# Four down-weight buffers in the expert loop of a hybrid decoder layer

## The diff under test

There are four down-weight buffers in place of two. The two new ones take the first 4096 columns of the work area, so the token lists (`tokens4`, `put_l`, `put_a`, `absent` and its neighbours) move elsewhere. Down weights of entries 2 and 3 are loaded ahead of the loop; in the loop the down weights of entry i are loaded right behind its up weights. TensorE chooses the down buffer by the loop's register `h` and by `r`, so the down functions stand in both arms of a branch, and a semaphore increment follows their waits.

```diff
@@ -188,9 +188,9 @@
         dest = view(9856, NT, TOPK).bitcast(I32)
         at8, col8 = (view(9920 + 128 * j, NE) for j in range(2))
         total = [view(10136 + 64 * j, NE) for j in range(2)]
-        absent, other, code = view(6144, NE), view(6208, NE), view(6272, NT)
+        absent, other, code = view(6656, NE), view(6720, NE), view(6784, NT)
         absent8, absent_t = view(9216, NE, NT), view(8704, 2, HALF)[0:NE]
-        put_l, put_a = (view(5120 + 512 * j, NE * NT, 1) for j in range(2))
+        put_l, put_a = (view(at, NE * NT, 1) for at in (4096, 8192))
         chunk = view(10112, TOPK).bitcast(I32)
         whole8 = view(10120, TOPK).bitcast(I32)
         sum8 = view(10128, TOPK)
@@ -201,11 +201,11 @@
         DOWN_AT = 4 * UP_N
         assert 2 * UP_N == HT_N and DOWN_AT + 2 * DOWN_N == HT_N + RING_N
         w13 = [mem[:, UP_N * b:UP_N * (b + 1)].rearrange("p (w k f) -> p w k f", w=2, k=KD) for b in range(4)]
-        w2 = [mem[:, DOWN_AT + DOWN_N * b:DOWN_AT + DOWN_N * (b + 1)].rearrange("p (k n) -> p k n", k=FK) for b in range(2)]
+        w2 = [mem[:, DOWN_AT + DOWN_N * b:DOWN_AT + DOWN_N * (b + 1)].rearrange("p (k n) -> p k n", k=FK) for b in range(4)]
 
         lists = view(16384, NE * NT, 2)
         weights2 = view(24576, NE * NT)
-        tokens4 = view(0, 4, NE * NT)
+        tokens4 = view(4608, 4, NE * NT)
         xg = [[view(12288, D), view(13312, D)], [view(20480, D), view(9248, D)]]
         xgT = [view(14336, KD, 2 * P), view(25600, KD, 2 * P)]
         ob = [[view(18432, D), view(19456, D)], [view(7168, D), view(21504, D)]]
@@ -560,26 +560,22 @@
                 store_shared(i)
             sp.wait_ge(s_H, NT)
             load_up(2, 2)
+            load_down(2, 2)
+            load_down(3, 3)
             for i in range(6, NT):
                 store_shared(i)
             sp.wait_ge(s_tab, 1)
             with sp.Fori(1, NI // 4) as it:
-                with sp.If(tokens(sp, 4 * it - 2) > 0):
+                with sp.If(tokens(sp, 4 * it) > 0):
                     for q in range(4):
                         i = 4 * it + q
                         with sp.If(tokens(sp, i) > 0):
                             sp.wait_ge(e_hT[0], i - 2)
-                            load_up(expert_of(sp, i, NE - 1), q)
+                            e = expert_of(sp, i, NE - 1)
+                            load_up(e, q)
+                            sp.wait_ge(e_O[0], i - 2)
+                            load_down(e, q)
                         sp.nop()
-                        with sp.If(tokens(sp, i - 2) > 0):
-                            sp.wait_ge(e_O[0], i - 2)
-                            load_down(expert_of(sp, i - 2, NE - 1), q % 2)
-                        sp.nop()
-                sp.nop()
-            for m in (NI - 2, NI - 1):
-                with sp.If(tokens(sp, m) > 0):
-                    sp.wait_ge(e_O[0], m)
-                    load_down(expert_of(sp, m, NE - 1), m % 2)
                 sp.nop()
 
 
@@ -1479,48 +1475,49 @@
                     pe.nop()
                 pe.nop()
 
-            def down(j, p, half):
+            def down(j, p, b, half):
                 for k in range(FK):
-                    mm = t.matmul(bank(out_bank[j] + half), hidT[p][:, k, P * j:P * (j + 1)], w2[p][:, k, half * BW:(half + 1) * BW],
+                    mm = t.matmul(bank(out_bank[j] + half), hidT[p][:, k, P * j:P * (j + 1)], w2[b][:, k, half * BW:(half + 1) * BW],
                                   start=(k == 0), stop=(k == FK - 1))
                 return mm
 
-            def down_half(j, p, k):
+            def down_half(j, p, b, k):
                 for half in range(2):
                     mm = t.matmul(psum[HALF * half:HALF * (half + 1), out_bank[j] + half, :], hidT[p][:, k, P * j:P * j + HALF],
-                                  w2[p][:, k, half * BW:(half + 1) * BW], start=(k == 0), stop=(k == FK - 1))
+                                  w2[b][:, k, half * BW:(half + 1) * BW], start=(k == 0), stop=(k == FK - 1))
                 return mm
 
-            def down_second(n, p):
+            def down_second(n, p, b):
                 outs.wait(e_ob[1])
                 outs.up()
                 outs.wait(e_hc[1])
                 with pe.If(n > P + HALF):
-                    down(1, p, 0)
-                    down(1, p, 1).then_inc(e_O[1], 1)
+                    down(1, p, b, 0)
+                    down(1, p, b, 1).then_inc(e_O[1], 1)
                 with pe.Else():
-                    down_half(1, p, 0)
-                    down_half(1, p, 1).then_inc(e_O[1], 1)
+                    down_half(1, p, b, 0)
+                    down_half(1, p, b, 1).then_inc(e_O[1], 1)
                 pe.nop()
 
-            def downs_begin(n, p, loads, now):
-                pe.wait_ge(e_v[p], loads)
+            def downs_begin(n, p, b, loads, now):
+                pe.wait_ge(e_v[b], loads)
                 pe.wait_ge(e_ob[0], now)
                 pe.wait_ge(e_hc[0], now)
+                pe.sem_inc(e_go, 1)
                 with pe.If(n > HALF):
                     with pe.If(n > P):
-                        down_second(n, p)
+                        down_second(n, p, b)
                     pe.nop()
-                    down(0, p, 0)
+                    down(0, p, b, 0)
                 with pe.Else():
-                    down_half(0, p, 0)
+                    down_half(0, p, b, 0)
                 pe.nop()
 
-            def downs_end(n, p):
+            def downs_end(n, p, b):
                 with pe.If(n > HALF):
-                    down(0, p, 1).then_inc(e_O[0], 1)
+                    down(0, p, b, 1).then_inc(e_O[0], 1)
                 with pe.Else():
-                    down_half(0, p, 1).then_inc(e_O[0], 1)
+                    down_half(0, p, b, 1).then_inc(e_O[0], 1)
                 pe.nop()
 
             def turn_tile(j):
@@ -1573,13 +1570,21 @@
                     pe.reg_mov(n_now, tokens(pe, i + 1))
                 pe.nop()
                 with pe.If(pe.snap(n_last) > 0):
-                    downs_begin(pe.snap(n_last), 1 - r, 32 * it + 16 * h + 16 * r, before)
+                    with pe.If(h > 0):
+                        downs_begin(pe.snap(n_last), 1 - r, 1 + r, 16 * (it + 1), before)
+                    with pe.Else():
+                        downs_begin(pe.snap(n_last), 1 - r, 3 * (1 - r), 16 * (it + r), before)
+                    pe.nop()
                 pe.nop()
                 with pe.If(n > 0):
                     turn_hidden(n, now)
                 pe.nop()
                 with pe.If(pe.snap(n_last) > 0):
-                    downs_end(pe.snap(n_last), 1 - r)
+                    with pe.If(h > 0):
+                        downs_end(pe.snap(n_last), 1 - r, 1 + r)
+                    with pe.Else():
+                        downs_end(pe.snap(n_last), 1 - r, 3 * (1 - r))
+                    pe.nop()
                 pe.nop()
                 pe.reg_mov(n_last, n)
 
@@ -1590,8 +1595,8 @@
                             pe_item(it, h, r)
                 pe.nop()
             with pe.If(pe.snap(n_last) > 0):
-                downs_begin(pe.snap(n_last), 1, 16 * (NI // 2), NI + 1)
-                downs_end(pe.snap(n_last), 1)
+                downs_begin(pe.snap(n_last), 1, 3, 16 * (NI // 4), NI + 1)
+                downs_end(pe.snap(n_last), 1, 3)
             pe.nop()
```

## What the kernel has to compute

```python
N_EXPERTS = 64
TOP_K = 8
D_FF_EXPERT = D_MODEL // 4
...
    def body(y, xs_b):
        rt, rw, e = xs_b
        xb = h_pad[rt]
        hid = jax.nn.silu(xb @ w1[e]) * (xb @ w3[e])
        ob = (hid @ w2[e]) * rw[:, None]
        return y.at[rt].add(ob.astype(y.dtype)), None
...
    shared = (jax.nn.silu(h @ ws1) * (h @ ws3)) @ ws2
    return y[:t] + shared
```

## The kernel as it stood

| what | before |
|---|---|
| time, median of 3 runs (lowest to highest) | 2500.66 us (2499.31 to 2502.9) |
| the profiled execution: its time, its span | 2500.65 us, 2498.9 us |
| TensorE matmul busy, share of the span | 2408.8 us, 96% |
| DMA issues of expert weights | 201, 1024.0 KB each |
| chain that ended last, from 1400 us on: up matmuls of full tiles (L1434) | 36.8% |
| the same: down matmuls of full tiles (L1484) | 18.9% |
| the same: scatters of the output (out_x) | 5.1% |
| the same: expert weight DMA | 1.5% |

### One profiled run, no edit

How to read it: one execution, slowest core, us unless ns; L and a number is a source line. 1 busy time by engine, 2 the same in 40 slices (tenths; PEclk the granted TensorE clock), 3 DMA queues, 4 the chain that set the end, 5 groups by cost and what they waited for, 6 DMA issues and landing times.

```text
span 2498.9 us, 32433 instructions
## 1 busy us (share of the span) xinstructions
PE 2408.8 (96%) x8542; PEld 1178.8 (47%) x8543; DVE 1184.2 (47%) x2728; ACT 482.5 (19%) x892; POOL 640.5 (26%) x653
## 2 busy tenths in 40 slices
PE   5999999999999999999999999899999999999997
PEld 2444444555544555566444554344444444444343
DVE  3367222666655666666244766333333333333432
ACT  3311000444431133332211121200000000000000
POOL 0000000000021100000211334554635644644641
PEclk9999999999999999999999999999999999999999
DMA  9112333443373233221444214588979989989995
GB/s 267 56 42 51 80 76 119 117 122 103 123 190 79 52 80 93 97 78 52 133 142 121 81 43 177 200 265 272 311 243 360 366 278 315 384 288 332 371 322 120
DMA packets 122932, 437.49 MB, mean 175 GB/s; under 512 B 22204, under 2 KB 24460, under 8 KB 97120
## 3 DMA queue, kind: packets, MB, share of 16 engines
q1 hardware_dynamic: 78208, 306.91, 35.2%
q0 software_dynamic: 44640, 129.49, 19.7%
HBM read 369.72 MB, written 73.93 MB: 178 GB/s over the span
## 4 chain that ended last, share of the span: by engine, by line
PE 84%; DVE 7%; DMA 5%; issue 2%; ACT 1%; POOL 0%; POOLq 0%; SPq 0%; DVEq 0%; ACTq 0%
PE psum L975 21%; PE psum L1434 16%; PE psum L1484 8%; PE psum L1039 8%; PE psum L1285 7%; PE psum L1439 4%; PE psum L1302 3%; PE psum L1242 2%; DMA out_x<-mem,put 2%; PE psum L1490 2%; PE psum L1346 2%; PE psum L1110 2%; PE psum L1120 2%; PE psum L1129 1%; DMA mem<-in_w_in 1%
## 5 line engine op out<-in xcount | busy, mean ns | idle before, releaser
L975 PE MATMUL psum<-mem 128*128 128x512 f32 x1536 | 691.4, 596 | 4.9 <-DMA mem<-in_w_in 4.9
L1434 PE MATMUL psum<-mem 128*128 x1008 | 444.7, 597 | 8.7 <-issue 7.1
L975 PEld LDWEIGHTS psum<-mem 128*128 128x128 f32 x1536 | 281.2, 192 | 298.6 <-issue 292.7
L779 POOL DMA_INDIRECT mem<-h_d,idx x312 | 316.6, 1015 | 301.7 <-DVE idx L2664 181.4
L1434 PEld LDWEIGHTS psum<-mem 128*128 128x128 f32 x1008 | 191.0, 191 | 258.2 <-issue 257.9
L1484 PE MATMUL psum<-mem 128*128 128x512 f32 x504 | 236.6, 602 | 4.1 <-DVE mem L2619 2.6
L2642 DVE TENSOR_TENSOR mem<-mem,psum 128x256 f32<-128x256 f32 x93 | 39.2, 421 | 394.9 <-ACT mem L1889 390.6
L1039 PE MATMUL psum<-mem 128*128 128x512 f32 x448 | 192.8, 593 | 0.0
L784 POOL DMA_INDIRECT out_x<-mem,put x93 | 142.0, 1526 | 164.5 <-issue 125.8
L1285 PE MATMUL psum<-mem 128*128 128x512 f32 x384 | 165.0, 593 | 0.0
L1889 ACT ACTIVATE mem<-psum 128x256 f32<-128x256 f32 x93 | 35.6, 383 | 629.5 <-PE psum L1434 495.2
(11 more groups left out here) (403 smaller groups left out, 2511.5 us busy)
## 6 DMA issues: line engine op xcount, KB each, us to landing
mem<-in_exp_w SPq DMA_DIRECT2D x201, 1024.0 KB, 10.4
mem<-in_w_in SPq DMA_DIRECT2D x16, 2048.0 KB, 14.1
proj_d<-mem SPq DMA_DIRECT2D x104, 256.0 KB, 2.0
mem<-in_ada_w POOLq DMA_DIRECT2D x16, 1024.0 KB, 6.3
mem<-proj_d POOLq DMA_DIRECT2D x56, 256.0 KB, 2.9
mem<-proj_d POOLq DMA_DIRECT2D x20, 512.0 KB, 5.4
mem<-in_ada_w SPq DMA_DIRECT2D x4, 2048.0 KB, 19.6
mem<-in_w_branch SPq DMA_DIRECT2D x3, 2048.0 KB, 7.8
```

Source lines behind the costliest of these rows:

```text
L779: g.indirect_dma_start(x[:, 2 * P * n:2 * P * (n + 1)], None, h2_q, bass.IndirectOffsetOnAxis(ap=idx[:, p, j, n:n + 1], axis=0), bounds_ch ...
L975: mm = t.matmul(bank(unit_bank(u)), l, r, start=(k == 0), stop=(k == KD - 1))
L1434: return t.matmul(bank(4 + j), xgT[r][:, k, P * j:P * (j + 1)], up_piece(h, r, k), start=(k == 0), stop=(k == KD - 1))
```

## Expected

TensorE was taken to set the pace in the expert loop. From 2500.66 us, 7.8 us of weight waits were subtracted and 2.3 us of control flow added: 2495.2 us, range 2484 to 2508 us.

## Measured

Run time stayed within half a per cent, up by 0.23%.

| what | before | after |
|---|---|---|
| time, median (lowest to highest), 22 runs each | 2500.3 us (2497.58 to 2503.09) | 2506.42 us (2502.01 to 2510.89) |
| ratio after to before, 95% interval | | 1.0023 (1.0016 to 1.0029) |
| span of the profiled execution | 2498.9 us | 2502.4 us |
| TensorE matmul busy | 2408.8 us | 2410.6 us |

The kernel became slower by about 6 us, though both profiles count the same instructions of every engine, the same 201 weight loads and the same bytes.

What follows compares the result with a forecast made beforehand.

Steps and rivals of the forecast that it cites:

- 2.3 us for the control flow: TensorE, expert loop: loss from two more buffer choices per entry and a semaphore increment, exposed at half tiles; 2.3 us.
- behind full tiles this hides: TensorE at full-tile entries: the added choices and increment hide there, so no loss was counted.
- 13 waits for issue: TensorE at half tiles: existing waits of 5.6 us, 0.43 us each, expected to grow some 0.2 us each.
- a gap of 1.11 us ahead of a next up product: After the last half-tile down, the next entry's weight load already stood 1.11 us for issue; cited as exposed control flow.
- The weight waits: TensorE at half-tile down matmuls: three waits for down weights on its path, all 7.8 us expected to go.
- The other side named in the prediction: Expert loop: wait returns at scatters or up weights, branches cost about 13 us, half exposed: 2507 us; slower given 0.21.
- moved token lists change no work: Token lists placed elsewhere: claimed to change no work, with no time in the sum.

## Afterwards

### Why the prediction was wrong

The prediction was 2495.2 us, a gain of about 5 us; measured were 2506.42 us against 2500.3 us, a loss of about 6 us, ratio 1.0023 (1.0016 to 1.0029). The time lies inside the predicted range of 2484 to 2508 us, but it moved the other way.

**The main cause: TensorE's two added choices of a buffer per entry.** With these choices and the increment put into the kernel before, two buffers and all loads as they were, it took 2510.41 us against 2500.63 us: 9.8 us. Its waits for issue, idle time for which the profile shows nothing that TensorE waited for, grew by 9.7 us. The changed kernel without the increment took 2505.49 us beside 2499.53 us, a ratio of 1.0022, so within about 3 us the choices are the cost. There are 201 / 3 = 67 entries (three weight loads each), so a mean of 0.15 us per entry.

**The step that failed: 2.3 us for the control flow, with "behind full tiles this hides" under it.** The sum counted the 13 waits for issue ahead of the second half of half-tile down products, each to grow by some 0.2 us. At these 13 places it was about right: they grew by 0.08 to 0.31 us each, 2.8 us in all. But it left nothing for any other place, though the prediction named a gap of 1.11 us ahead of a next up product. In the traces of before and after, waits for issue in the loop rose from 32 to 43 and from 16.4 to 25.6 us, by 9.2 us:

- Ahead of the next up product they rose from 9.5 to 14.4 us. Behind the second half of a full-tile down product alone they rose from 2.5 to 5.4 us, so behind full tiles it does not hide.
- Ahead of the second half of full-tile down products there was none over 0.15 us, and then there were 1.0 us: 0.26 us at three entries and 0.21 us at one.
- Three more, of 0.35 us each, came up at the half-tile entries at which TensorE had stood for weights before.
- Ahead of the first half, where the first choice stands behind the long run of up products, they fell from 1.3 to 0.8 us: here the choice hides.

So the cost sits around the second half of the down product, and the second choice encloses that. At a full-tile entry the turn of the hidden rows ahead of it is four short matmuls of 0.63 us in all; the second half followed at once before and TensorE stood 0.26 us ahead of it after the change. With one choice per entry, placed ahead of the whole down product, the gaps behind the turn were back at their old lengths, and the kernel took 2500.5 us, no different from before. The waits ahead of the next up product stayed, 13.9 us. The end of the choice stands there in both kernels; that it is what lengthens them is likely but was not tried alone.

The Trainium skill, in "Advanced Engine Details and Errata", section "Control Flow Timing", puts a compare-and-branch at about 108 ns and a plain branch at about 51 ns. The 0.12 us by which one half-tile gap grew (0.64 to 0.76 us) is near one compare-and-branch; the 0.26 us at a full tile are more than one of each, 0.16 us by that page, an estimate.

**The weight waits: right that they go, too large what that is worth.** TensorE's 7.8 us of waits for expert weights are absent after the change. But in two kernels with the loop written out, without any choice, four buffers took 2488.76 us and two 2493.68 us: 4.9 us, where 8.7 us of weight waits had gone. The traces of that pair show waits that came back at VectorE: TensorE's for it rose from 9.9 to 15.4 us, and VectorE's own for the scatters from 40.0 to 46.3 us. In the changed kernel TensorE's waits for VectorE rose from 8.0 to 11.2 us, but VectorE's own for the scatters fell from 38.4 to 33.7 us; the return shows there in the chain of work that ended last, which between 2272 and 2324 us runs through four scatters of 8.03 to 12.12 us, where before it held a weight load of 16.34 us. Between 2300 and 2400 us the DMA engines are at 1.01 in both.

**The other side named in the prediction** was 2507 us: the added branches at 0.2 us for 67 entries, half of it exposed, and no gain, as the wait returns at scatters or up weights. That its time lies so near the 2506.42 us is luck: the control flow cost 9.8 us where it had about 6.5 us, and the buffers gave 4.9 us where it had nothing. A part of the wait did return at scatters; at the up weights none was seen.

**The sum by the runs:** + 9.8 us for the control flow and - 4.9 us for the buffers make + 4.9 us; measured were + 6.1 us. The difference of 1.2 us lies within the intervals (the changed kernel's alone is about 1.6 us to either side). The 4.9 us come from the written-out loop; with the choices in both kernels the buffers gave 2510.41 - 2506.42 = 4.0 us.

**That moved token lists change no work** was not tried alone; the written-out kernel with four buffers moves them too and is faster than that with two, so they cannot hide a large loss.

### What to carry to other kernels

Before a buffer is chosen by a branch, look at the timeline of the engine at the very place. Behind the long run of up products here the choice showed no new wait; behind the few short matmuls of the turn and around the second half it did, and over 67 entries this came to 9.8 us. When the cost is estimated from gaps that the trace already shows, count all the places where the added branches run, and not only those of one line. Put one choice ahead of the longest run of work, or write the loop out so that none is needed: the same four buffers took 2506.42 us with two choices, 2500.5 us with one and 2488.76 us with none (there the choices of the up products and the increment went too). When a wait for a load is removed where the DMA engines are full, subtract what the next user of them, here the scatter, takes back.

### What was not expected of the hardware

Writing TensorE's loop out over h, with two buffers as before, gave 7.0 us (2500.63 to 2493.68 us), more than two further buffers did. Its waits for issue ahead of the up products fell from 9.5 to 2.2 us; how much of this is the choices of the up products, and how much the place of the up weights that is no longer worked out from a register, was not told apart. The Trainium skill, in "Runtime: NRT & Kernel Launch", section "Instruction fetch mechanics", says that a taken branch to a page of code outside the current window stalls on a fetch. The runs here give no sign of such a stall: with the loop written out its body stands twice in the code, and the kernel is faster, and the instruction queue moved 49 packets before, 50 after the change and 50 with the loop written out.

The semaphore increment cost nothing measurable (2505.49 us without it, 2506.42 us with it). It stands ahead of the first half, behind the up products, where the choice shows no new wait either; behind the short matmuls it was not tried.
